# Gathering an expert's two rows with one transfer, in a kernel of six layers' work on one core

## What was changed

The tables `u` and `v` are laid out side by side, so that an expert is one row of 8 KB. One indirect DMA per slot brings both halves (1 MB) into one of 7 buffers of 8 KB per partition. VectorE uses the first half, TensorE the second, and the buffer is free after the sum on TensorE. The activation (GELU on ScalarE, weight on VectorE) is done for two slots at a time, two slots behind the gather, and no longer for a whole unit. TensorE does all sums; VectorE's accumulator is gone. The weight ring has 4 buffers and not 5, the diagonal ring 4 and not 3, and in the mixer between the layers the gates are run ahead of the projections.

```diff
-        WRt = sb("WR", [128, 5, 2048])
-        BCt = sb("BC", [128, 5, 1024])
-        NG = 12
-        GRt = self.BIG[:, 0:NG * 1024].rearrange("p (s n) -> p s n", s=NG)
+        WRt = sb("WR", [128, 4, 2048])
+        BCt = sb("BC", [128, 4, 1024])
+        NG = 7
+        GRt = self.BIG[:, 0:NG * 2048].rearrange("p (s n) -> p s n", s=NG)
...
-        self.DG = Slots([sb(f"dg{i}", [128, 128]) for i in range(3)])
+        self.DG = Slots([sb(f"dg{i}", [128, 128]) for i in range(4)])
...
             for j in range(16):
-                if u < len(units):
-                    self.u_gather(l, u, j)
-                    self.u_dot(l, u, j, units[u][0])
-                if u:
-                    self.v_gather(l, u - 1, j)
-                    vector = (j * nv) // 16 != (j + 1) * nv // 16 and j < 15
-                    self.v_sum(l, u - 1, j, b, h, vector, not acc)
-                    acc = acc or vector
+                self.gather(l, u, j)
+                self.u_dot(l, u, j, b)
+                if j % 2:
+                    self.activate(l, u, j - 1)
+                elif j:
+                    self.v_sums(l, u, j - 2, b, h)
+                elif u:
+                    self.v_sums(l, u - 1, 14, *units[u - 1])
...
+    def v_sums(self, l, u, j, b, h):
+        self.weigh(l, u, j)
+        if h == 0 and j == 0:
+            self.block_begin(l, b)
+        for i in (j, j + 1):
+            self.v_sum(l, u, i, b, h)
...
-        run(projections(), gates)
+        run(gates, projections())
...
-    def gather(self, table, l, u, j):
-        m = self.m
-        row = m.GR.take(table, l, u, j)
-        self.wait_ge(m.dve.at("index", l, u), *m.GR.emptied(table, l, u, j))
-        self.e.indirect_dma_start(row, None, m.A[f"p_{table}"], bass.IndirectOffsetOnAxis(
-            ap=m.IDX[:, u % 4, j:j + 1], axis=0)).then_inc(*m.GR.landing(table, l, u, j))
+    def gather(self, l, u, j):
+
+        m = self.m
+        row = m.GR.take(l, u, j)
+        self.wait_ge(m.dve.at("index", l, u), *m.GR.emptied(l, u, j))
+        self.e.indirect_dma_start(row, None, m.A["p_uv"], bass.IndirectOffsetOnAxis(
+            ap=m.IDX[:, u % 4, j:j + 1], axis=0)).then_inc(*m.GR.landing(l, u, j))
...
-    o["p_u"] = c(a["p_u"].reshape(32768, 1024))
-    o["p_v"] = c(a["p_v"].reshape(32768, 1024))
+    o["p_uv"] = c(np.concatenate([a["p_u"], a["p_v"]], axis=2).reshape(32768, 2048))
```

More of the change, by code:

```diff
@@ L126, in __init__ @@
         self.HT = sb("HT", [128, 8, 512])
-        self.BIG = sb("BIG", [128, 16384])
-        WRt = sb("WR", [128, 5, 2048])
-        BCt = sb("BC", [128, 5, 1024])
-        NG = 12
-        GRt = self.BIG[:, 0:NG * 1024].rearrange("p (s n) -> p s n", s=NG)
-        self.QT = self.BIG[:, NG * 1024:16384].rearrange("p (b h t) -> p b h t", b=4, h=8)
+        self.BIG = sb("BIG", [128, 18432])
+        WRt = sb("WR", [128, 4, 2048])
+        BCt = sb("BC", [128, 4, 1024])
+        NG = 7
+        GRt = self.BIG[:, 0:NG * 2048].rearrange("p (s n) -> p s n", s=NG)
+        self.QT = self.BIG[:, NG * 2048:18432].rearrange("p (b h t) -> p b h t", b=4, h=8)
         PSt = ctx.enter_context(nc.psum_tensor("PS", [128, 8, 512], F32))
@@ L136, in __init__ @@
         self.PQ = Slots([PSt[:, 4 + i, :] for i in range(4)])
-        self.W = Slots([WRt[:, i, :] for i in range(5)], [sem(f"w{i}_landed") for i in range(5)])
+        self.W = Slots([WRt[:, i, :] for i in range(4)], [sem(f"w{i}_landed") for i in range(4)])
         self.BC = Slots([BCt[:, i, :] for i in range(4)], [sem(f"bc{i}_landed") for i in range(4)])
-        self.VACC = BCt[:, 4, :]
         self.GR = Slots([GRt[:, i, :] for i in range(NG)], [sem(f"row{i}_gathered") for i in range(NG)])
@@ L188, in __init__ @@
         self.c_bT = H[:, 2:4, :].rearrange("p b n -> p (b n)").rearrange("p (u t) -> p u t", u=8)
[L189 to L192, removed]
+        self.c_kT = BIG[:, 16384:17408].rearrange("p (h t) -> p h t", h=4)
+        self.c_KD = BIG[:, 17408:17664]
+        self.c_st = [BIG[:, 17664 + 256 * i:17920 + 256 * i] for i in range(2)]
+        self.c_KE = BIG[:, 18176:18432].rearrange("p (b t) -> p b t", b=2)
         self.c_v = X[:, 2:4, :]
@@ L204, in __init__ @@
         self.l_dcs = BIG[:, 12800:12816].rearrange("p (u c) -> p u c", u=4)
-        self.l_st = BIG[:, 15360:15408].rearrange("p (i c) -> p i c", i=8)
-        self.l_mv = BIG[:, 15408:15424].rearrange("p (i c) -> p i c", i=8)
-        self.l_sd = BIG[:, 15424:15432]
+        self.l_st = BIG[:, 17408:17456].rearrange("p (i c) -> p i c", i=8)
+        self.l_mv = BIG[:, 17456:17472].rearrange("p (i c) -> p i c", i=8)
+        self.l_sd = BIG[:, 17472:17480]
         self.l_r = H[:, 0:2, :]
@@ L263, in v_late @@
     def v_late(self, b):
-        return self.BIG[:, 12288 + b * 1024:13312 + b * 1024]
+        return self.BIG[:, 14336 + b * 1024:15360 + b * 1024]
     def u_of(self, late, b):
@@ L318 @@
     queries_mm = query_rows = query_flip = keys_load = route_scores = route_top = route_pairs = nothing
-    route_pick = route_which = route_hot = route_index = route_weights = peer_begin = unit_begin = nothing
-    activate = u_gather = u_dot = v_gather = v_sum = add_acc = tiles = gate_rows = gate_sums = nothing
+    route_pick = route_which = route_hot = route_index = route_weights = block_begin = gather = nothing
+    activate = weigh = u_dot = v_sum = tiles = gate_rows = gate_sums = nothing
     ctx_decay = ctx_flip = ctx_state = lat_begin = lat_decay = lat_flip = lat_scaled = lat_scores = nothing
@@ L332, in write @@
         run(self.chunk_mlp([2], False))
-        self.peer(0, [2, 3, 0, 1], self.late_mixing(), (8, 8, 6, 0),
+        self.peer(0, [2, 3, 0, 1], self.late_mixing(),
                   [(set(), self.modulation(1, 0, 4)), (set(), self.modulation(1, 4, 8)), ({2, 3}, self.gla_ctx())])
@@ L336, in write @@
         next(rest)
-        self.peer(1, [0, 1], rest, (6, 0), [])
+        self.peer(1, [0, 1], rest, [])
         self.sb_ssm()
@@ L546, in route, with finish @@
         self.route_weights(l, u)
-    def finish(self, l, b, acc, gate, gain, shift):
+    def finish(self, l, b, gate, gain, shift):
         m = self.m
-        if acc:
-            self.add_acc(l, b)
         self.spread(gate, "b")
@@ L577, in others, with peer @@
             yield from work
-    def peer(self, l, order, late, by_vector, more):
+    def peer(self, l, order, late, more):
         m, A = self.m, self.m.A
@@ L588, in peer @@
         rest, extra, ends = self.prepare_rest(l, order, late), self.others(more), iter(())
-        for u in range(len(units) + 1):
+        for u, (b, h) in enumerate(units):
             while u + 1 < len(units) and units[u + 1][0] not in self.prepared:
@@ L592, in peer @@
             nxt = self.route(l, u + 1, *units[u + 1]) if u + 1 < len(units) else iter(())
-            if u:
[L594 to L604, removed]
-            for j in range(16):
-                if u < len(units):
-                    self.u_gather(l, u, j)
-                    self.u_dot(l, u, j, units[u][0])
-                if u:
-                    self.v_gather(l, u - 1, j)
-                    vector = (j * nv) // 16 != (j + 1) * nv // 16 and j < 15
-                    self.v_sum(l, u - 1, j, b, h, vector, not acc)
-                    acc = acc or vector
+            names = ("mod", "peer", l, 5, b), ("ln_g", l, 1, b), ("ln_b", l, 1, b)
+            if h == 7:
+                self.fetch(names[0], m.mod_row(l, 5, STREAM[b]), m.mod_stored(l, 5), "b")
+                self.fetch(names[1], A["ln_g"][l, 1], (), "b")
+                self.fetch(names[2], A["ln_b"][l, 1], (), "b")
+            for j in range(16):
+                self.gather(l, u, j)
[6 more added lines that the diff above has]
+                    self.v_sums(l, u - 1, 14, *units[u - 1])
+                    if h == 0:
+                        for _ in ends:
+                            pass
+                        ends = self.finished(l, units[u - 1][0])
                 next(nxt, None)
@@ L623, in peer @@
                 pass
[L624 to L628, removed]
+        self.v_sums(l, u, 14, b, h)
+        for work in (ends, self.finished(l, b), extra):
             for _ in work:
@@ L631, in peer, with finished @@
         self.barrier("peer done", l)
+    def v_sums(self, l, u, j, b, h):
[4 more added lines that the diff above has]
+            self.v_sum(l, u, i, b, h)
+    def finished(self, l, b):
+        return self.finish(l, b, ("mod", "peer", l, 5, b), ("ln_g", l, 1, b), ("ln_b", l, 1, b))
     def gla_gates(self, blks, bT, raw, pace):
@@ L699, in projections @@
                 self.load_slab(("b_in", "lat", i), w, i * 512)
+                yield from beats(4 * i)
                 yield from self.cols_work(("b_in", "lat", i), heads, self.HT_lat, lambda name, h: self.evac(
@@ L1047, in route_scores, with block_begin @@
             *self.done("route", l, u))
-    def unit_begin(self, l, b):
+    def block_begin(self, l, b):
         m = self.m
```

(35 more changed lines are left out.)

## The program it belongs to

```python
def peer_ffn(h, w_q, sub_keys, u_tab, v_tab):
    ...
        top_s, pos = lax.top_k(cand_s, PEER_TOPK)
        idx = jnp.take_along_axis(cand_i, pos, axis=-1)
        wts = jax.nn.softmax(top_s, axis=-1).astype(xb.dtype)
        act = jax.nn.gelu(jnp.einsum('thkd,td->thk', u_tab[idx], xb)) * wts
        return jnp.einsum('thk,thkd->td', act, v_tab[idx])
```

## The kernel as it stood

| | before |
|---|---|
| time, median of 3 runs | 3951.41 us (3943.22 to 3965.15) |
| profiled execution, its time / its span | 3951.3 us / 3950.1 us |
| TensorE matmul busy | 2942.3 us (74%) |
| VectorE busy | 2229.6 us (56%) |
| GpSimd busy | 1806.6 us (46%) |
| ScalarE busy | 692.9 us (18%) |
| data moved by DMA | 1042.99 MB, mean 264 GB/s |
| of that by the indirect gathers | 805.40 MB |

### Its profile

How to read it: one execution, slowest core, us unless ns; L and a number is a source line. 1 busy time by engine, 2 the same in 40 slices (tenths; PEclk the granted TensorE clock), 3 DMA queues, 4 the chain that set the end, 5 groups by cost and what they waited for, 6 DMA issues and landing times. The chain is left out here.

```text
span 3950.1 us, 24596 instructions
## 1 busy us (share of the span) xinstructions
PE 2942.3 (74%) x7400; PEld 1363.4 (35%) x7400; DVE 2229.6 (56%) x4853; ACT 692.9 (18%) x1498; POOL 1806.6 (46%) x1563
## 2 busy tenths in 40 slices
PE   7758787787556776867788476567767648998898
PEld 2223333211112332322244232223223536656573
DVE  1257687856777778766313577776662882015301
ACT  0012112201112211222132121112211311003100
POOL 0045577766787777677400267777773000000000
PEclk9879888898777887899899687878898879998999
DMA  7578898999999899899731589999996203433243
GB/s 277 181 281 299 305 332 316 352 402 372 352 345 344 318 362 339 292 358 366 278 135 64 194 314 358 346 350 355 359 358 261 107 32 117 160 112 107 95 151 117
DMA packets 330455, 1042.99 MB, mean 264 GB/s; under 512 B 31748, under 2 KB 33028, under 8 KB 329812
## 3 DMA queue, kind: packets, MB, share of 16 engines
q0 software_dynamic: 221184, 805.40, 55.5%
q1 hardware_dynamic: 108724, 235.79, 16.7%
q10 hardware_dynamic: 416, 0.23, 0.0%
HBM read 1040.16 MB, written 1.15 MB: 264 GB/s over the span
## 5 line engine op out<-in xcount | busy, mean ns | idle before, releaser
L1061 PE MATMUL PS<-BIG,dg 128*128 128x512 f32 x2304 | 1321.7, 715 | 632.6 <-ACT dg L1434 285.7
L2206 POOL DMA_INDIRECT BIG<-in_p_u_dram,IDX x768 | 886.0, 1154 | 854.5 <-DVE WT L1796 454.1
L1802 DVE CUSTOM_DVE_ANT_0 BIG<-BIG,H 128x1024 f32<-128x1024 f32 x768 | 933.8, 1220 | 296.0 <-DMA BIG<-in_p_u_dram,IDX 271.8
L2206 POOL DMA_INDIRECT BIG<-in_p_v_dram,IDX x768 | 903.0, 1176 | 333.2 <-issue 178.9
L1061 PEld LDWEIGHTS PS<-BIG,dg 128*128 128x128 f32 x2304 | 472.5, 221 | 1414.1 <-issue 952.6
L998 PE MATMUL PS<-HT,WR 128*128 128x256 f32 (+1 forms) x1632 | 365.1, 385 | 10.6 <-DMA WR<-in_mlp_w_dram 4.2
L998 PEld LDWEIGHTS PS<-HT,WR 128*128 128x128 f32 (+1 forms) x1632 | 310.3, 191 | 66.7 <-issue 18.4
L998 PE MATMUL PS<-WR,HT 128*128 128x512 f32 x672 | 315.0, 622 | 14.0 <-DMA WR<-in_b_w_in_dram 8.1
L1434 ACT ACTIVATE dg<-ident,ACTV 128x128 f32<-128x128 f32 x576 | 211.8, 395 | 629.3 <-PE PS L1061 330.9
L1821 DVE SCALAR_TENSOR_TENSOR BC<-BIG,ACTV,BC 128x1024 f32<-128x1024 f32 x188 | 241.4, 1284 | 27.3 <-DMA BIG<-in_p_v_dram,IDX 8.3
L1247 PE MATMUL PS<-WR,BIG 128*128 128x512 f32 x512 | 220.3, 592 | 1.9 <-DVE BIG L2108 1.9
(11 more groups left out here) (268 smaller groups left out, 2382.6 us busy)
## 6 DMA issues: line engine op xcount, KB each, us to landing
WR<-in_mlp_w_dram SPq DMA_DIRECT2D x64, 1024.0 KB
WR<-in_w_mod_dram SPq DMA_DIRECT2D x48, 1024.0 KB
WR<-in_b_w_in_dram SPq DMA_DIRECT2D x18, 1024.0 KB
WR<-in_a_w_in_dram SPq DMA_DIRECT2D x16, 1024.0 KB
WR<-in_p_w_q_dram SPq DMA_DIRECT2D x16, 1024.0 KB
BIG<-in_p_u_dram,IDX POOLq DMA_INDIRECT x768
BIG<-in_p_v_dram,IDX POOLq DMA_INDIRECT x768
WR<-in_a_w_out_dram SPq DMA_DIRECT2D x8, 1024.0 KB
```

Source lines behind the costliest of these rows:

```text
L1061: mm = self.e.matmul(po[:, half, :], dg[:, :], row[:, half * 512:(half + 1) * 512], start=h == 0 and j == 0, stop=h == 7 and j == 15)
L1802: self.e.tensor_tensor_reduce(row, row, m.H[:, b, :], 1.0, 0.0, ALU.mult, ALU.add, m.ACTV[:, u % 4, j:j + 1]).then_inc(*self.done("dot", l ...
L2206: self.e.indirect_dma_start(row, None, m.A[f"p_{table}"], bass.IndirectOffsetOnAxis(ap=m.IDX[:, u % 4, j:j + 1], axis=0)).then_inc(*m.GR.l ...
```

## On the chip

New time over old: 1.0603, so slower.

The kernel after takes 4188.43 us (median of 10 runs, 4176.46 to 4205.21), beside 3947.31 us before in the same session (3930.59 to 3974.25): a ratio of 1.0603, 95% interval 1.0572 to 1.0633. It is 241 us slower. The profiled execution took 4177.57 us with a span of 4176.3 us, which is 226.2 us more than the span before.

A forecast was written before the change was run, and what follows sets the result against it. DMA transfers were taken to bound both gather stages, with TensorE tying in layer 0. Sum: 3951 - 124 - 65 + 60 + 20 = about 3842 us, 8 times in 10 between 3710 and 3995 us.

The forecast's parts named there:

- In both gather stages the transfers set the pace: Both layers' gather stages before the change: DMA limits, share 0.93 and 0.92 at 341 and 339 GB/s, 1554 and 800 us.
- 1430 us of transfers beside about 1400 of TensorE's matmuls: Layer 0 after the change: DMA time 1430 us, TensorE about 1490 or perhaps 1400 us at a kept clock, a tie.
- perhaps 20 us: Whole kernel: cost of buffers held from gather to sum and of one weight buffer less, perhaps 20 us.
- 124 - 60 = 64 us: Layer 0: 124 us gained by faster transfers, some 60 us taken back because TensorE ties with DMA.
- The gain of the longer rows: Both gather stages: about 370 GB/s where 340 was, so 1430 and 735 us, a gain of 124 and 65 us.
- my own reading of the packets: DMA queues before: 22.9 bytes per ns for gathers against 22.4 for weights, so length alone gives a few per cent at most.
- the 65 forecast: Layer 1's gathers: 800 us become 735, a gain of 65 us, with TensorE having room at 620 of 735.
- GpSimd would get out of the way: Gather stages: GpSimd, close behind DMA at about 1.16 us per issue, halves its issues, 768 for 1536, leaving the race.
- TensorE's extra sums: 192 sums move from VectorE to TensorE at 2.29 us each, 440 us in all, 152 of them in layer 0.
- half of a gain that never came: Layer 0: half of the 124 us transfer gain, some 60 us, taken back for TensorE's added sums.
- The clock did rise as I had thought possible: Layer 0: a denser TensorE might keep its clock up, taking perhaps 1400 us instead of about 1490 at the old clock.
- The way to the other side: TensorE, waiting on each pair's activation, limits layer 0: some 1600 us, layer 1 gains nothing, 4010 us; over 0.5% slower: chance 0.26.

## Review

### Why the prediction was wrong

**The main cause: the distance between the dot and the sum.** The kernel after does the sums two slots behind their dots, in place of a unit behind. TensorE's sums then need a weight that VectorE makes behind its newest dot, and VectorE's way to that dot leads through steps that need TensorE's other products: a ring of waits, gone round in most pairs: of the 208 pairs in the first 416 slots of layer 0, in which the mixing and modulation share the loop (the dense part), ScalarE waited for the weight in 172 and TensorE for ScalarE's diagonal in 155. In a kernel with separate buffers for u and v, with the same instructions and only their distances changed (sums 16 slots behind their dots or 2, GELU and weight 5 and 6 or 1 and 2), the time went from 4009.44 to 4262.55 us. That is 253 us, most of it where the change lost its time: a slot of the dense part took 3.56 us at the far distances and 4.15 at the near ones, and 3.47 before and 4.13 after the change. At the far distances ScalarE waited for no weight there.

**What the loss is made of.** Moving all sums to TensorE in the kernel before cost 65 us (4023.48 us). Doing GELU and weights by pairs, with the sums 16 slots behind, added nothing that can be seen: 4009.44 us, 63 us over the kernel before in its own session. The near distances cost 253 us. The rest is the difference between the kernel with the near distances and the one after, 4262.55 - 4188.43 = 74 us in the other direction: the joint row and buffer gave it, together with the smaller weight ring and the mixer's order, which were not tried apart. These steps lead from the kernel before to the one after, so that their sum must come to the 241 us measured, but for the 12 us by which the kernel before differed between sessions; it is a bill and no proof. The proof is the pair of kernels that differ in the distances alone.

**"In both gather stages the transfers set the pace": right of the kernel before (DMA share 0.93 and 0.92), and no more of the kernel after.** I set the capacities of the engines side by side and took the larger: in layer 0 1430 us of transfers beside about 1400 of TensorE's matmuls. What the new order would make the engines wait for each other had no term in that sum; the buffers held to the sum got, with the weight ring, "perhaps 20 us". This is the step that failed. Layer 0 was to gain 124 - 60 = 64 us and lost 225.9, and the near distances alone cost 253 us where the sum had nothing for them. The same work in that order could no longer run side by side: in the dense part of layer 0, 1718 us long, TensorE was busy 1301 us, VectorE 884 us and the DMA engines 0.76 of the time. VectorE's waits there were 796 us, of which 711 ended with ScalarE or TensorE and 86 with the landing of a row; before the change they were 321, 256 and 47.

**The gain of the longer rows: right in kind, too low in the quiet part, lost in the dense.** I forecast 370 GB/s for 340, 9% more, though my own reading of the packets had said a few per cent at most. The last 96 slots of layer 0, where little else runs (the quiet part), went at 397 GB/s for 346, and layer 1 gained 27.5 us, of the 65 forecast; the dense part of layer 0 fell to 284 GB/s. Per byte the longer rows were 9% faster in stretches with no other transfers, so that the 9% was right by luck more than by the reading. That GpSimd would get out of the way was right for its work (802.8 us of issues, 1789.0 before) and empty for the time: it waited for buffers instead.

**TensorE's extra sums: close, and in part by luck.** I took 60 us back for them, as half of a gain that never came; alone, with transfers as they were, they cost 65. A sum took 1599.0 / 768 = 2.08 us of busy time after the change, a little under the 2.29 before. The clock did rise as I had thought possible: with all sums on TensorE it was 0.93 in the dense part where it had been 0.84.

**The way to the other side named the right thing at the wrong price.** It had TensorE wait on each pair's activation, with 100 us of idle time in layer 0's stage and an end at 4010 us (a stage of 1600 us for 1554 gives 3997). TensorE's wait for diagonals grew from 285.7 to 676.7 us in all. It also had TensorE become the limit, which it did not: it was busy for 76% of the dense part. A sign of the price was in the profile before: in the dense part VectorE already waited 111 us and ScalarE 587 us for TensorE, and the change hung TensorE's sums behind VectorE.

**What stays open.** The mixer between the layers and the rest of the kernel are 15 and 13 us longer. With 5 weight buffers and the old order of the mixer the mixer took 268 to 270 us in every run, with 4 and the new order 280 to 283; which of the two it is was not tried. Nor was a joint buffer at a far distance: held for 16 slots, it would need a ring of more than 16 buffers where there are 7. A distance between 2 and 16, of which 7 buffers could hold some, was not tried either, nor GELU, weight and sum moved one at a time.

The waiting on buffers is an example of a releaser that misleads. The Trainium skill, page Perfetto Trace Analysis, section Optimization Strategy, says that the same gap repeating on the engine that should be saturated can mean that there is not enough memory for the next tile. GpSimd waited 1870 us in all for a joint buffer. That memory was short held in the quiet stretches, where 6 joint buffers in place of 7 took 3.05 us a slot for 2.57, and it did not hold in the dense part, where they took 4.25 for 4.13: there the buffers came back late because their consumers waited for each other.

### What to carry to other kernels

Before two stages are moved closer together on engines that run their instructions in program order, follow one item round: if the second engine's work needs the first's newest result, and the first's next work needs the second, they can end up taking turns, however idle both are. A producer and a consumer that share engines with other work want some distance; here 2 slots were too few and 16 enough. Joining their buffers, when there are few of them, takes that distance away, so a joint transfer must pay for it. When an engine waits for buffers, take one buffer away and read the time of each stage: only where it follows the count are the buffers the limit. The total can mislead, as it did here.

### What the runs showed of the hardware

A row of 8 KB moved as one packet, and faster per byte than one of 4 KB. In stretches in which the DMA engines moved almost nothing but gathers, 140 us of the kernel before and 200 us of the kernel after, the queue's packets, MB and share of 16 engines were, before and then after:

```profile
q0 software_dynamic: 14039, 51.13, 97.9%
```

```profile
q0 software_dynamic: 11173, 81.34, 99.8%
```

That is 0.979 x 140 x 16 / 14039 = 156 ns for 3642 bytes on average and 0.998 x 200 x 16 / 11173 = 286 ns for 7280 bytes: 23.3 and 25.5 bytes per ns and engine, 9% more. That a row is one packet is seen in the second stretch: 1244 of its packets have under 512 bytes, and the other 9929 at 8192 bytes are the 81.34 MB. The Trainium skill, page Perfetto Trace Analysis, section DMA Optimizations, says that batching small transfers into ones of 4 KB or 8 KB can improve throughput much; this trace agrees in direction, with 9% from 4 to 8 KB.

GpSimd's issue of 128 rows took no longer for rows twice as long: 1045 ns on average for 8 KB, 1154 and 1176 ns for 4 KB, and 0.94 us at the least in both. And with work taken off TensorE its granted clock was lower: with half of the sums left out its mean over the span was 0.819 where it was 0.897, between the levels of 1.2 and 2.4 GHz (0.50 and 1.00), and the records of the sums took 851 ns on average for 672. Work taken off TensorE was therefore not all gained: half of the sums would be 787 us at the old length of a record, and its busy time fell by 451 us (3173.1 to 2722.4).
